# Banded attention in three half-width pieces per query block, with 64x64 tiles for the mixed piece

## The chip, the cores and the metric

One Trainium2 chip, all 8 cores. Each core runs the same program on one of the 8 sequences of the batch. The metric is device time in microseconds of the slowest core.

## The reference

One decoder layer on x of shape (8, 4096, 1024):

```
x = x + 0.5 * SwiGLU_1(RMSNorm(x))
h = RMSNorm(x)
[conv_glu | q | k | v | gate_logits] = h @ W_in
a = ConformerConv(conv_glu)
b = SlidingWindowGQA(q, k, v)          # QK-norm, T5 bias, sinks
x = x + W_out(sigmoid(g_a) * a + sigmoid(g_b) * b)
x = x + 0.5 * SwiGLU_2(RMSNorm(x))
```

The attention is the part that matters here. There are 16 query heads and 4 key heads of width 64. A query sees the keys of its own block of 128 and of the block before, and of those only the ones at a distance of 0 to 127:

```python
dist = qi + BLOCK - kj                       # (128, 256)
in_win = (dist >= 0) & (dist < WINDOW)       # WINDOW = BLOCK = 128
s = q @ k.T / 8 + rel_bias[bucket(dist)]     # masked outside in_win
m = max(max(s), sink);  p = exp(s - m)
p = p / (sum(p) + exp(sink - m));  o = p @ v
```

So of the 128x128 scores against the old block only the part with key index above query index counts, and of those against the new block only the part with key index up to query index. Cut into 64x64 quarters, one quarter of each is empty: old keys 0 to 63 against queries 64 to 127, and new keys 64 to 127 against queries 0 to 63.

## The kernel before

The program is one list of operations for five engines. Each operation has an estimated cost; a planner in the kernel (`Prog.schedule`) places them one after another in time, each on its engine, and so fixes the order of every engine's queue and the PSUM banks of every tile. Ties go to the operation that was written first. A tile of n banks with `keep=k` may be placed on TensorE only if n + k banks are unclaimed at that moment, and starts when its n-th bank is free. Operations on different engines wait for each other by semaphores.

The layer runs in stages: the first feed-forward part, then convolution and gates, then the attention stage, then the second feed-forward part. The attention stage has eight rounds t of 512 tokens. Round t holds `att(t, n)` for four query blocks n, and between them `qkv` for round t+1 and `merge` and `outp` for round t-1, so TensorE has other work between the pieces of attention.

`att` handles a query block in two halves p, each of 8 heads: two key heads i (on 64 rows of the array each) by 4 query heads g. For each p and each role (0 is the old block of keys, 1 the new one):

- `scores`: two matmuls, 64 rows by 128 keys, 512 columns (4 heads by 128 queries), into 2 banks,
- `exp`: two ScalarE activations of 512 columns from PSUM into `et`,
- `pt`: one GpSimd product of 1024 columns with the table `EB`, which holds exp(bias), 0 outside the band,
- `av`: two matmuls of `vb` and two of `ones` (for the sum of the row), 128 rows by 64 columns of weights, 512 moving columns, accumulated over the roles in the 2 banks of tile `bo`.

Then `den` (VectorE adds the sink, ScalarE takes Ln and Exp(-x)) and `o` (VectorE multiplies). All matmuls are issued by the helper at L480, all activations by that at L501, DMAs by L516, transposing DMAs by L513; `pt` is L959, `den` L975, `o` L982. The tables `EB` are loaded as four tiles of 1024 columns after gate steps of the stage before. `et` is a ring of 2, `pt` of 4.

Of the kernel before, what the change touches and what calls it, by code (L numbers as in the profile page):

```python
# [8 lines left out]
F32 = mybir.dt.float32  # L9
# [328 lines left out]
def build():  # L338
# [4 lines left out]
    def din(name, shape, dtype=F32):  # L343
        return nc.dram_tensor(name, shape, dtype, kind="ExternalInput").ap()
# [12 lines left out]
    wo_d = din("wo", [4, 128, 2048])  # L357
    kk_d = din("kk", [8, 128, 768])
    cmask_d = din("cmask", [128, 8])
    eb_d = din("eb", [128, 4096])  # L360
    g1_d = din("g1", [D])
    g2_d = din("g2", [D])
    g3_d = din("g3", [D])
# [49 lines left out]
    toep = [buf("toep%d" % i, 172 + 3 * i, [4, 3, 128], BF16) for i in range(3)]  # L413
    tfB = [buf("tfB%d" % i, [0, 2, 182, 184, 186, 188][i], [T], F32) for i in range(6)]

    EB = [buf("EB%d" % i, [194, 198, 202, 112][i], [D], F32) for i in range(4)]
    hMs = [buf("hM%d" % i, [88, 64][i], [KC, T], BF16) for i in range(2)]
    qns = [buf("qn%d" % i, [96, 206][i], [KC, T], BF16) for i in range(2)]
    kn = buf("kn", 72, [2, 8, 128], BF16)
# [2 lines left out]
    wQ = [buf("wQ%d" % i, [116, 120, 124, 128, 144, 148][i], [KC, 256], BF16) for i in range(6)]  # L422
    sq = [buf("sq%d" % i, 160 + i, [T], BF16) for i in range(3)]
    rs = [buf("rs%d" % i, 163 + 2 * i, [T], F32) for i in range(3)]
    et = [buf("et%d" % i, 169 + 2 * i, [2, T], BF16) for i in range(2)]
    pt = [buf("pt%d" % i, 173 + 2 * i, [2, T], BF16) for i in range(4)]
    tfM = [buf("tfM%d" % i, 182 + 2 * i, [T], F32) for i in range(4)]
    sg = [buf("sg%d" % i, 132 + 2 * i, [T], F32) for i in range(6)]
    xnM = [buf("xnM%d" % i, 104 + 2 * i, [D], BF16) for i in range(2)]
# [78 lines left out]
    def pool(fn, ins, outs, cost, tag=""):  # L508
        return P.add("pool", fn, ins, outs, cost, tag=tag)

    def dma(q, key, out, in_, ins, outs, nbytes, transpose=False, after=(), tag=""):
        if transpose:
            fn = lambda e: e.dma_start_transpose(out=out, in_=in_)  # L513
            cost = 4.8 * nbytes / (T * D * 2)
        else:
            fn = lambda e: e.dma_start(out=out, in_=in_)  # L516
            cost = 0.42 if q == "sp" else 0.7
        o = P.add(q, fn, ins, outs, cost, dma=key, nbytes=nbytes, after=after, tag=tag)
        o.tr = transpose
        o.cast = q == "pool" and nbytes >= 1 << 18  # L520
        return o
# [346 lines left out]
    for step in seq:  # L868
        if step[0] == "glu":
            if ng < 16:  # L870
                load_pair("wG%d" % (ng % 4), wG[ng % 4], wb_d[ng % 8])
                ng += 1
            glu(step[1], step[2])
            if step == ("glu", 0, 6):
                load_hb(4)
                bcast_row("c0", lng, lng_d)
                bcast_row("c1", lnb, lnb_d)
        elif step[0] == "gate":
            if ns < 16:
                load_pair("wS%d" % (ns % 3), wS[ns % 3], wb_d[8 + ns % 8])  # L880
                ns += 1
            m_ = gates(step[1], step[2])
            if step == ("gate", 0, 7):
                for t in range(5, 8):
                    load_hb(t)
            if step in (("gate", 0, 3), ("gate", 0, 5)):
                for j in range(step[2] - 3, step[2] - 1):
                    dma("sp", "eb%d" % j, EB[j].v().ap, eb_d[:, j * D:(j + 1) * D], [], [EB[j].v()], 128 * D * 4, after=[m_])
            if step == ("gate", 0, 7):
                for j in range(4):  # L890
                    act(EB[j].v(), EB[j].v(), AF.Exp, D)
                act(snk.v(), snk.v(), AF.Exp, 8)
            if step == ("gate", 1, 4):
                for j in range(6):
                    load_wq(j, [])
                load_hm(0)
        elif step[0] == "conv":
            conv(step[1], step[2])
        else:
            lnorm(step[1], range(step[2], step[3]))  # L900
# [39 lines left out]
    def att(t, n):  # L940
        o, qn = ob[t % 2], qns[t % 2]
        blk = 4 * t + n
        roles = [1] if blk == 0 else [0, 1]
        for p in range(2):
            bo = bank(2)
            made = []
            for role in roles:
                ks = (blk - 1 + role) % 8
                bs = bank(2, keep=2)
                last_s = mm([PS(bs)],  # L950
                            lambda bs=bs, p=p, ks=ks: [
                                (ps[:, bs.banks[i], :], kn.t[64 * i:64 * i + 64, p, ks, :],
                                 qn.t[64 * i:64 * i + 64, 4 * p:4 * p + 4, 128 * n:128 * n + 128], True, True) for i in range(2)],
                            [kn.v(p, ks), qn.v(slice(4 * p, 4 * p + 4), slice(128 * n, 128 * n + 128))], 0.33, tag="scores")
                e_ = etr.next()
                for i in range(2):
                    act(e_.v(i), PS(bs, i), AF.Exp, T, tag="exp")
                p_ = ptr.next()
                pool(lambda e, e_=e_, p_=p_, j=2 * p + role: e.tensor_tensor(  # L959
                    out=p_.t[:].rearrange("p a n -> p (a n)"), in0=e_.t[:].rearrange("p a n -> p (a n)"), in1=EB[j].t[:], op=ALU.mult),  # L960
                    [e_.v(), EB[2 * p + role].v()], [p_.v()], 2.2, tag="pt")
                made.append((role, ks, p_))
            for role, ks, p_ in made:
                st, sp = role == roles[0], role == roles[-1]

                def mms(bo=bo, p_=p_, ks=ks, st=st, sp=sp, p=p):
                    out = []
                    for i in range(2):
                        out.append((ps[64 * i:64 * i + 64, bo.banks[0], :], vb.t[:, ks, 64 * (2 * p + i):64 * (2 * p + i) + 64], p_.t[:, i, :], st, sp))
                    for i in range(2):  # L970
                        out.append((ps[64 * i:64 * i + 64, bo.banks[1], :], ones.t[:], p_.t[:, i, :], st, sp))
                    return out
                mm([PS(bo)], mms, [p_.v(), vb.v(ks), ones.v()], 0.56, tag="av", after=[last_s])
            d_ = tfMr.next()
            dve(lambda e, v=PS(bo, 1), d_=d_, p=p: e.tensor_tensor(  # L975
                out=d_.t[:].rearrange("p (g q) -> p g q", q=128), in0=v.ap.rearrange("p (g q) -> p g q", q=128),
                in1=snk.t[:, 4 * p:4 * p + 4].rearrange("p (g o) -> p g o", o=1).to_broadcast([128, 4, 128]), op=ALU.add),
                [PS(bo, 1), snk.v()], [d_.v()], T, tag="den")
            act(d_.v(), d_.v(), AF.Ln, T, tag="den")
            act(d_.v(), d_.v(), AF.Exp, T, scale=-1.0, tag="den")  # L980
            ov = o.v(slice(4 * p, 4 * p + 4), slice(128 * n, 128 * n + 128))
            dve(lambda e, v=PS(bo, 0), d_=d_, ov=ov: e.tensor_tensor(  # L982
                out=ov.ap, in0=v.ap.rearrange("p (g q) -> p g q", q=128),
                in1=d_.t[:].rearrange("p (g q) -> p g q", q=128), op=ALU.mult), [PS(bo, 0), d_.v()], [ov], T, tag="o")

    def merge(t, fcs):
        o = ob[t % 2]
# [115 lines left out]
def lay_out(inp):  # L1103
# [18 lines left out]
    for q in range(16):  # L1122
        for b in range(3):
            for r in range(16):
                lag = 16 * b + r - q
                if 0 <= lag <= CW - 1:
                    lags[:, :, q, :, b, r] = dk[CW - 1 - lag].reshape(8, 16, 8).transpose(0, 2, 1)
    eb = np.full((128, 2, 2, 2, 4, 128), -1e4, np.float32)
    bk = np.array([bucket_of(d) for d in range(128)])
    kk, qq = np.meshgrid(np.arange(128), np.arange(128), indexing="ij")  # L1130
    for role in range(2):
        dist = qq + 128 - kk if role == 0 else qq - kk
        ok = (dist >= 0) & (dist < 128)
        for p in range(2):
            for i in range(2):
                for g in range(4):
                    col = a["rel_bias"][bk[np.clip(dist, 0, 127)], (2 * p + i) * 4 + g]
                    eb[:, p, role, i, g, :] = np.where(ok, col, np.float32(-1e4))
    sk = a["attn_sinks"]
    snk = np.zeros((128, 8), np.float32)  # L1140
    for p in range(2):
# [14 lines left out]
        "eb": eb.reshape(128, 4096),  # L1156
# [21 lines left out]
```

How the kernel before makes its waits and increments, by code:

```python
                def body(e):  # L1077
                    for ws, o in lists[name]:
                        for k, v in ws:
                            e.wait_ge(sems[k], v)
                        inst = o.fn(e)
                        inst.then_inc(sems[o.val[0]], 16 if o.dma is not None else 1)
                    if name == "sp":
                        for k, v in fin.items():
                            e.wait_ge(sems[k], v)
```

## Time and profile before

| what | value |
|---|---|
| time, median of 3 runs | 3038.55 us (3031.0 to 3047.01) |
| profiled execution | 3036.41 us |
| its span, slowest core | 3034.8 us |
| spans of the cores | 3018.6 to 3034.8 us |
| granted TensorE clock, mean | 0.996 to 0.998 |
| attention stage, first score matmul to last output matmul | about 1470 to 2138 us |

The span is the time from the first to the last instruction of the slowest core. TensorE appears as PE (matmuls) and PEld (weight loads, which overlap the matmuls), VectorE as DVE, ScalarE as ACT, GpSimd as POOL. The recorded duration of a matmul includes the time to fill and drain the array, so consecutive matmuls overlap in the record, and the distance between two starts is what a matmul costs. `128*64` in a matmul's row is the shape of its tile of the array (rows * columns), `128x512` the output.

### The profile page before, as it was taken

Reading aid. Unit: us, or ns where it says so; the run is one execution under the profiler, and the core shown is the slowest. Engines: PE = TensorE matmul, PEld = TensorE weight load, DVE = VectorE, ACT = ScalarE, POOL = GpSimd, SP = SyncE. Lnnn points to the kernel's source line nnn. Section 1 sums busy time; section 2 is a strip of 40 time slices with the busy share of each in tenths; the row PEclk is TensorE's granted clock in tenths of the full one; section 3 lists DMA queues with packets and bytes.
Section 4 is the critical chain, followed back from the end, with each engine's and each line's share of the span. In section 5 each row is a group of like instructions: output and inputs, shape, how many; then the busy total and the mean of one; then the engine's idle time right before and its main releaser. Section 6 shows DMA issues by size and latency. Waiting matters only on the chain.

```text
span 3034.8 us, 41593 instructions; the slowest of 8 cores (3018.6 to 3034.8 us)
## 1 busy us (share of the span) xinstructions
PE 2973.1 (98%) x14660; PEld 1340.0 (44%) x14660; DVE 1236.7 (41%) x1700; ACT 836.3 (28%) x1482; POOL 743.4 (24%) x655
## 2 busy tenths in 40 slices
PE   6999999999999999999899999999999999999998
PEld 3444444444444454454334434434444444444443
DVE  4323345423344223757444454553323333223333
ACT  4111123211123222414666656642211111111110
POOL 3100012100003434293465555563000000000000
PEclk9999999999999999999999999999999999999999
DMA  7514249513148677967934545689442139332102
GB/s 181 92 23 70 35 115 239 105 21 60 21 100 218 133 181 174 221 121 231 179 81 138 143 140 149 161 194 237 138 90 42 21 69 228 87 63 35 18 1 111
DMA packets 330440, 354.09 MB, mean 117 GB/s; under 512 B 228352, under 2 KB 230400, under 8 KB 330240
## 3 DMA queue, kind: packets, MB, share of 16 engines
q1 hardware_dynamic: 295104, 252.82, 29.7%
q0 software_dynamic: 35136, 98.62, 20.4%
q8 instruction: 124, 2.03, 0.3%
q14 instruction: 76, 0.62, 0.1%
HBM read 294.79 MB, written 117.44 MB: 136 GB/s over the span
## 4 chain that ended last, share of the span: by engine, by line
PE 91%; DMA 3%; DVE 2%; SPq 1%; issue 1%; ACT 1%; POOL 1%; DVEq 0%; ACTq 0%; POOLq 0%
PE ps L480 91%; DMA zsh<-z_s 1%; SPq L513 1%; DMA z_s<-zfm 1%; DVE bst L828 1%; DMA sg<-sig_s 1%; DVE y L836 0%; DMA x<-x 0%; DVE y L838 0%; SPq L516 0%; ACT rs L501 0%; DMA hA<-xn 0%; POOL pt L959 0%; ACT tfM L501 0%; ACT et L501 0%
## 5 line engine op out<-in xcount | busy, mean ns | idle before, releaser
L480 PE MATMUL ps<-hA,wup 128*128 128x512 bf16 x5632 | 1226.7, 379 | 1.4 <-DVE sg L999 0.7
L480 PEld LDWEIGHTS ps<-hA,wup 128*128 128x128 bf16 x5632 | 551.1, 98 | 667.0 <-issue 5.7
L480 PE MATMUL ps<-wdn,hid 128*128 128x512 bf16 x2768 | 605.0, 379 | 0.0
L501 ACT ACTIVATE tfA<-ps 128x512 f32<-128x512 f32 x352 | 209.8, 597 | 1432.9 <-PE ps L480 1430.6
L644 DVE TENSOR_TENSOR hid<-ps,tfA 128x512 bf16<-128x512 f32 x346 | 238.9, 691 | 878.2 <-PE ps L480 867.4
L658 DVE SCALAR_TENSOR_TENSOR x<-ps,x 128x512 f32<-128x512 f32 x512 | 351.4, 690 | 228.9 <-PE ps L480 228.6
L480 PEld LDWEIGHTS ps<-wdn,hid 128*128 128x128 bf16 x2768 | 270.7, 98 | 326.7 <-issue 0.3
L959 POOL TENSOR_TENSOR pt<-et,EB 128x1024 bf16<-128x1024 bf16 x126 | 270.2, 2167 | 136.4 <-ACT et L501 135.0
L480 PE MATMUL ps<-hB,wG 128*128 128x512 bf16 x1024 | 229.2, 379 | 0.0
L480 PE MATMUL ps<-hB,wS 128*128 128x512 bf16 x1024 | 224.0, 379 | 0.0
L501 ACT ACTIVATE tfB<-ps 128x512 f32<-128x512 f32 x192 | 112.0, 595 | 318.8 <-PE ps L480 267.0
L802 POOL TENSOR_TENSOR toep<-kk,cmask_t 128x1536 bf16<-128x1536 bf16 x64 | 174.4, 2746 | 58.6 <-PE ps L480 52.9
L516 POOL DMA_DIRECT2D wup<-w2u x44 | 23.7, 538 | 547.4 <-PE ps L480 463.7
L501 ACT ACTIVATE et<-ps 128x512 bf16<-128x512 f32 x252 | 135.2, 597 | 80.6 <-PE ps L480 75.2
L480 PE MATMUL ps<-hM,wQ 128*128 128x512 bf16 x640 | 152.1, 383 | 1.2 <-ACT rs L501 0.5
L480 PEld LDWEIGHTS ps<-hB,wS 128*128 128x128 bf16 x1024 | 100.0, 98 | 119.4
L999 DVE SCALAR_TENSOR_TENSOR sg<-sg,ps 128x512 f32<-128x512 f32 x128 | 87.5, 685 | 155.0 <-PE ps L480 135.2
L480 PEld LDWEIGHTS ps<-hB,wG 128*128 128x128 bf16 x1024 | 98.7, 98 | 112.0
L480 PE MATMUL ps<-cact,wM 128*128 128x512 bf16 x512 | 122.9, 383 | 2.9 <-DVE sg L999 2.0
L480 PE MATMUL ps<-o,wM 128*128 128x512 bf16 x512 | 121.7, 381 | 0.4 <-ACT et L501 0.3
L1002 POOL TENSOR_TENSOR mg<-sg,sg 128x512 bf16<-128x512 f32 x64 | 81.0, 1270 | 158.5 <-DVE sg L999 144.9
L480 PE MATMUL ps<-wO,mg 128*128 128x512 bf16 x512 | 116.2, 380 | 1.3 <-POOL mg L1002 1.3
(79 smaller groups left out, 1817.1 us busy)
## 6 DMA issues: line engine op xcount, KB each, us to landing
x<-x SPq DMA_DIRECT2D x96, 512.0 KB, 7.8
sig_s<-tfB SPq DMA_DIRECT2D x128, 256.0 KB, 5.0
sg<-sig_s SPq DMA_DIRECT2D x128, 256.0 KB, 3.6
wup<-w1u POOLq DMA_DIRECT2D x44, 512.0 KB, 6.8
wup<-w2u POOLq DMA_DIRECT2D x44, 512.0 KB, 7.4
xM<-x SPq DMA_DIRECT2D x32, 512.0 KB, 5.6
x<-xM SPq DMA_DIRECT2D x32, 512.0 KB, 5.0
out<-x SPq DMA_DIRECT2D x32, 512.0 KB, 3.6
```

The lines of the kernel that those rows point to most:

```text
L480: inst = e.matmul(o, l, r, start=st, stop=sp)
L501: return e.activation(**kw)
L513: fn = lambda e: e.dma_start_transpose(out=out, in_=in_)
L516: fn = lambda e: e.dma_start(out=out, in_=in_)
L644: dve(lambda e, v=PS(bb), tf=tf, hv=hv: e.tensor_tensor(out=hv.ap, in0=v.ap, in1=tf.t[:], op=ALU.mult), [PS(bb), tf.v()], [hv], T)
L658: dve(lambda e, v=PS(b), xv=xv: e.scalar_tensor_tensor(out=xv.ap, in0=v.ap, scalar=0.5, in1=xv.ap, op0=ALU.mult, op1=ALU.add), [PS(b), xv] ...
L802: pool(lambda e, tp=tp, G=G: e.tensor_tensor(out=tp.t[:].rearrange("p g b (r c) -> p (g b r) c", c=8), in0=kk[c % 2].t[:, 192 * G:192 * G ...
L828: dve(lambda e, r=r, j=j, st=st: e.bn_stats(out=st.t[:, 6 * j:6 * j + 6], in_=y.t[:, r, 512 * j:512 * j + 512]), [y.v(r, slice(512 * j, 51 ...
L959: pool(lambda e, e_=e_, p_=p_, j=2 * p + role: e.tensor_tensor(out=p_.t[:].rearrange("p a n -> p (a n)"), in0=e_.t[:].rearrange("p a n -> ...
L999: dve(lambda e, v=PS(b), s_=s_: e.scalar_tensor_tensor(out=s_.t[:], in0=s_.t[:], scalar=1.0, in1=v.ap, op0=ALU.add, op1=ALU.mult), [PS(b), ...
L1002: pool(lambda e, mv=mv, sgs=sgs: e.tensor_tensor(out=mv.ap, in0=sgs[0][0].t[:], in1=sgs[1][0].t[:], op=ALU.add), [sgs[0][0].v(), sgs[1][0] ...
```

## The change

Each query block is cut into halves of 64 queries. Queries 0 to 63 take the whole old block of keys and new keys 0 to 63; queries 64 to 127 take the whole new block and old keys 64 to 127. The two whole pieces are matmuls of 256 columns (4 heads by 64 queries) on tiles as before. The two remaining 64x64 quarters of both key heads form one mixed piece: four matmuls on four 64x64 tiles of the array. The empty quarters are left out. Per (block, p) there are now one `scores` operation into 4 banks (256 of 512 columns used in each), two `exp` of 512 columns and two of 256, three `pt` of 512 columns, and one `av` operation that accumulates queries 0 to 63 in one bank and 64 to 127 in the other, the values in columns 0 to 255 and the sums in 256 to 511. `den` and `o` are done by halves. `EB` is two tiles of 3 x 512, `et` is 2 tiles of 3 x 512, `pt` 3 tiles of 3 x 512.

```diff
-    eb_d = din("eb", [128, 4096])
+    eb_d = din("eb", [128, 3072])
-    EB = [buf("EB%d" % i, [194, 198, 202, 112][i], [D], F32) for i in range(4)]
+    EB = [buf("EB%d" % i, 194 + 6 * i, [3, T], F32) for i in range(2)]
-    et = [buf("et%d" % i, 169 + 2 * i, [2, T], BF16) for i in range(2)]
-    pt = [buf("pt%d" % i, 173 + 2 * i, [2, T], BF16) for i in range(4)]
+    et = [buf("et%d" % i, 169 + 3 * i, [3, T], BF16) for i in range(2)]
+    pt = [buf("pt%d" % i, [175, 178, 112][i], [3, T], BF16) for i in range(3)]
...
-        roles = [1] if blk == 0 else [0, 1]
+        new, old = blk % 8, (blk - 1) % 8
+        lo = 0 if blk else 1
+        mp = slice(None) if blk else slice(0, 64)
+        rows = range(2) if blk else range(1)
+        q0 = 128 * n
         for p in range(2):
+            bs = bank(4, keep=2)
+            keys = [old, new]
+            def scores(bs=bs, p=p):
+                out = []
+                for hf in range(lo, 2):
+                    for i in range(2):
+                        out.append((ps[:, bs.banks[i], 256 * hf:256 * hf + 256], kn.t[64 * i:64 * i + 64, p, keys[hf], :],
+                                    qn.t[64 * i:64 * i + 64, 4 * p:4 * p + 4, q0 + 64 * hf:q0 + 64 * hf + 64], True, True))
+                for i in range(2):
+                    for r in rows:
+                        out.append((ps[64 * r:64 * r + 64, bs.banks[2 + i], 0:256],
+                                    kn.t[64 * i:64 * i + 64, p, keys[1 - r], 64 * r:64 * r + 64],
+                                    qn.t[64 * i:64 * i + 64, 4 * p:4 * p + 4, q0 + 64 * r:q0 + 64 * r + 64], True, True))
+                return out
+            last_s = mm([PS(bs)], scores, kv + [qn.v(slice(4 * p, 4 * p + 4), slice(q0, q0 + 128))], 0.45, tag="scores")
+            e_, p_ = etr.next(), ptr.next()
+            for i in range(2):
+                c = slice(256 * lo, T)
+                ev, pv, bv = e_.v(i, c), p_.v(i, c), EB[p].v(i, c)
+                act(ev, PS(bs, i, lambda a, c=c: a[:, c]), AF.Exp, T - 256 * lo, tag="exp")
+                pool(lambda e, ev=ev, pv=pv, bv=bv: e.tensor_tensor(out=pv.ap, in0=ev.ap, in1=bv.ap, op=ALU.mult),
+                     [ev, bv], [pv], 1.15, tag="pt")
+            for i in range(2):
+                act(e_.v(2, slice(256 * i, 256 * i + 256), p=mp), PS(bs, 2 + i, lambda a: a[mp, 0:256]), AF.Exp, 256, tag="exp")
+            ev, pv, bv = e_.v(2, p=mp), p_.v(2, p=mp), EB[p].v(2, p=mp)
+            pool(lambda e, ev=ev, pv=pv, bv=bv: e.tensor_tensor(out=pv.ap, in0=ev.ap, in1=bv.ap, op=ALU.mult),
+                 [ev, bv], [pv], 1.15, tag="pt")
             bo = bank(2)
-            for role in roles:
-                bs = bank(2, keep=2)
...
+            def mms(bo=bo, p_=p_, p=p):
+                out = []
+                def lhs(w, i, k, rr):
+                    return ones.t[rr, :] if w else vb.t[rr, k, 64 * (2 * p + i):64 * (2 * p + i) + 64]
+                for w in range(2):
+                    for hf in range(lo, 2):
+                        for i in range(2):
+                            out.append((ps[64 * i:64 * i + 64, bo.banks[hf], 256 * w:256 * w + 256], lhs(w, i, keys[hf], slice(None)),
+                                        p_.t[:, i, 256 * hf:256 * hf + 256], w == 0, w == 1 and hf not in rows))
+                for w in range(2):
+                    for i in range(2):
+                        for r in rows:
+                            rr = slice(64 * r, 64 * r + 64)
+                            out.append((ps[64 * i:64 * i + 64, bo.banks[r], 256 * w:256 * w + 256], lhs(w, i, keys[1 - r], rr),
+                                        p_.t[rr, 2, 256 * i:256 * i + 256], w == 0 and r < lo, w == 1))
+                return out
+            mm([PS(bo)], mms, [p_.v(), ones.v()] + [vb.v(k) for k in keys[lo:]], 0.85, tag="av", after=[last_s])
             d_ = tfMr.next()
+            for hf in range(2):
+                dv = d_.v(slice(256 * hf, 256 * hf + 256), f=lambda a: a.rearrange("p (g q) -> p g q", q=64))
+                dve(lambda e, v=PS(bo, hf, lambda a: a[:, 256:512].rearrange("p (g q) -> p g q", q=64)), dv=dv, p=p: e.tensor_tensor(
+                    out=dv.ap, in0=v.ap, in1=snk.t[:, 4 * p:4 * p + 4].rearrange("p (g o) -> p g o", o=1).to_broadcast([128, 4, 64]), op=ALU.add),
+                    [PS(bo, hf), snk.v()], [dv], 256, tag="den")
             act(d_.v(), d_.v(), AF.Ln, T, tag="den")
             act(d_.v(), d_.v(), AF.Exp, T, scale=-1.0, tag="den")
+            for hf in range(2):
...
+                dve(lambda e, v=PS(bo, hf, lambda a: a[:, 0:256].rearrange("p (g q) -> p g q", q=64)), dv=dv, ov=ov: e.tensor_tensor(
+                    out=ov.ap, in0=v.ap, in1=dv.ap, op=ALU.mult), [PS(bo, hf), dv], [ov], 256, tag="o")
```

The operations that go: the estimates given to the planner were 0.33 for each of two `scores`, 0.56 for each of two `av` and 2.2 for each of two `pt`.

## Rows read from the trace of the kernel before

**Rows 1.** The page, busy time and share of the span, per engine.

```profile
PE 2973.1 (98%) x14660; PEld 1340.0 (44%) x14660; DVE 1236.7 (41%) x1700; ACT 836.3 (28%) x1482; POOL 743.4 (24%) x655
```

**Rows 2.** Windows: each engine's busy us (instructions), granted clock, DMA share, GB/s.

```profile
1500.00:1520.00 20.00, 18.96 (x103) 7.24 (x102) 9.66 (x15) 16.36 (x31) 9.17 (x5) 1.00 0.72 124
1520.00:1540.00 20.00, 17.91 (x96) 6.54 (x94) 8.08 (x12) 17.20 (x33) 17.75 (x9) 1.00 0.00 1
1600.00:2000.00 400.00, 399.81 (x2040) 160.26 (x2041) 199.11 (x289) 243.51 (x469) 225.01 (x124) 1.00 0.55 145
2000.00:2040.00 40.00, 35.36 (x165) 13.05 (x164) 21.42 (x25) 18.09 (x37) 27.74 (x18) 0.91 0.98 249
```

**Rows 3.** Waits in the attention stage: us in total, times, longest.

```profile
PE ps L480 <- POOL pt L959: 5.0, 3, 3.3
```

**Rows 4.** Waits of TensorE from 1600 to 2000 us.

```profile
PE ps L480 <- ACT et L501: 0.2, 1, 0.2
```

**Rows 5.** Groups of instructions in the attention stage, shapes apart.

```profile
L959 POOL TENSOR_TENSOR pt<-et,EB 128x1024 bf16<-128x1024 bf16 x126 | 270.2, 2167 | 136.4 <-ACT et L501 135.0 <-ACT ms L501 0.8 <-issue 0.2
L501 ACT ACTIVATE et<-ps 128x512 bf16<-128x512 f32 x252 | 135.2, 597 | 80.6 <-PE ps L480 75.2 <-POOL pt L959 5.3
...
L480 PE MATMUL ps<-pt,vb 128*64 128x512 bf16 x252 | 51.4, 404 | 5.5 <-POOL pt L959 5.0 <-ACT rs L501 0.6
...
L480 PE MATMUL ps<-qn,kn 64*128 64x512 bf16 x250 | 44.4, 386 | 4.0 <-DVE qn L928 2.8 <-ACT et L501 0.8 <-DVE sg L999 0.5
...
L975 DVE TENSOR_TENSOR tfM<-ps,snk_t 128x512 f32<-128x512 f32 x64 | 43.8, 685 | 28.7 <-PE ps L480 28.7
```

**Rows 6.** Timeline of TensorE's matmuls: start, duration, engine, line, operation.

```profile
1702.71 0.39 PE L480 MATMUL ps<-qn,kn 64*128 64x512 bf16 x2
1703.03 1.05 PE L480 MATMUL ps<-wQ,hM 128*128 128x256 bf16 x8
1704.01 0.41 PE L480 MATMUL ps<-pt,vb 128*64 128x512 bf16 x2
1704.25 0.38 PE L480 MATMUL ps<-pt,ones 128*64 128x512 bf16 x2
1704.56 0.39 PE L480 MATMUL ps<-qn,kn 64*128 64x512 bf16 x2
...
1714.21 1.89 PE L480 MATMUL ps<-o,wM 128*128 128x512 bf16 x8
1715.94 1.89 PE L480 MATMUL ps<-cact,wM 128*128 128x512 bf16 x8
```

**Rows 7.** Timeline of weight loads: first the pair, then its second load alone.

```profile
1530.83 0.13 PEld L480 LDWEIGHTS ps<-pt,ones 128*64 128x64 bf16 x2
...
1530.85 0.11 PEld L480 LDWEIGHTS ps<-pt,ones 128*64 128x64 bf16 x1
```

**Rows 8.** Work of other sizes: 256 columns on VectorE, products, the mask table.

```profile
L1002 POOL TENSOR_TENSOR mg<-sg,sg 128x512 bf16<-128x512 f32 x63 | 79.8, 1270 | 157.2 <-DVE sg L999 143.7 <-PE ps L480 13.6
...
L938 DVE CAST vb<-ps 128x256 bf16<-128x256 f32 x28 | 11.9, 424 | 37.0 <-PE ps L480 37.0
...
L501 ACT ACTIVATE EB<-EB x4: 1039/1052/1057, 1081.4 to 1141.0; 128x1024 f32<-128x1024 f32 x4
```

**Rows 9.** Timeline of ScalarE and VectorE behind the matmuls of group 6.

```profile
1703.55 1.08 ACT L501 ACTIVATE et<-ps 128x512 bf16<-128x512 f32 x2
...
1710.02 0.69 DVE L982 TENSOR_TENSOR o<-ps,tfM 128x512 bf16<-128x512 f32 x1 [0.89 <-ACT tfM L501]
```

**Rows 10.** Timeline of GpSimd and of TensorE at the stage's exit.

```profile
2006.06 0.59 POOL L516 DMA_DIRECT2D wup<-w2u  x1 [12.01 <-DMA hA<-xn]
...
2010.13 0.41 PE L480 MATMUL ps<-pt,vb 128*64 128x512 bf16 x2 [3.29 <-POOL pt L959]
```

More of the change, by code:

```diff
@@ L886, in build @@
             if step in (("gate", 0, 3), ("gate", 0, 5)):
-                for j in range(step[2] - 3, step[2] - 1):
-                    dma("sp", "eb%d" % j, EB[j].v().ap, eb_d[:, j * D:(j + 1) * D], [], [EB[j].v()], 128 * D * 4, after=[m_])
+                j = (step[2] - 3) // 2
+                dma("sp", "eb%d" % j, EB[j].v().ap, eb_d[:, j * 1536:(j + 1) * 1536].rearrange("p (a n) -> p a n", n=T), [], [EB[j].v()],
+                    128 * 1536 * 4, after=[m_])
             if step == ("gate", 0, 7):
-                for j in range(4):
-                    act(EB[j].v(), EB[j].v(), AF.Exp, D)
+                for j in range(2):
+                    for i in range(3):
+                        act(EB[j].v(i), EB[j].v(i), AF.Exp, T)
                 act(snk.v(), snk.v(), AF.Exp, 8)
@@ L942, in att @@
         blk = 4 * t + n
-        roles = [1] if blk == 0 else [0, 1]
-        for p in range(2):
-            bo = bank(2)
-            made = []
-            for role in roles:
-                ks = (blk - 1 + role) % 8
-                bs = bank(2, keep=2)
[L950 to L967, printed above, removed]
-                    for i in range(2):
[L969 to L973, printed above, removed]
-            d_ = tfMr.next()
[L975 to L978, printed above, removed]
@@ new lines, in att @@
+        new, old = blk % 8, (blk - 1) % 8
[3 more added lines that the diff above has]
+        q0 = 128 * n
+        for p in range(2):
+            bs = bank(4, keep=2)
[12 more added lines that the diff above has]
+                return out
+            kv = [kn.v(p, k) for k in keys[lo:]]
+            last_s = mm([PS(bs)], scores, kv + [qn.v(slice(4 * p, 4 * p + 4), slice(q0, q0 + 128))], 0.45, tag="scores")
[11 more added lines that the diff above has]
+                 [ev, bv], [pv], 1.15, tag="pt")
+            bo = bank(2)
+            def mms(bo=bo, p_=p_, p=p):
[8 more added lines that the diff above has]
+                for w in range(2):
+                    for i in range(2):
+                        for r in rows:
[4 more added lines that the diff above has]
+            mm([PS(bo)], mms, [p_.v(), ones.v()] + [vb.v(k) for k in keys[lo:]], 0.85, tag="av", after=[last_s])
+            d_ = tfMr.next()
+            for hf in range(2):
[3 more added lines that the diff above has]
+                    [PS(bo, hf), snk.v()], [dv], 256, tag="den")
@@ L979, in att @@
             act(d_.v(), d_.v(), AF.Ln, T, tag="den")
             act(d_.v(), d_.v(), AF.Exp, T, scale=-1.0, tag="den")
[L981 to L984, printed above, removed]
+            for hf in range(2):
+                dv = d_.v(slice(256 * hf, 256 * hf + 256), f=lambda a: a.rearrange("p (g q) -> p g q", q=64))
+                ov = o.v(slice(4 * p, 4 * p + 4), slice(q0 + 64 * hf, q0 + 64 * hf + 64))
+                dve(lambda e, v=PS(bo, hf, lambda a: a[:, 0:256].rearrange("p (g q) -> p g q", q=64)), dv=dv, ov=ov: e.tensor_tensor(
+                    out=ov.ap, in0=v.ap, in1=dv.ap, op=ALU.mult), [PS(bo, hf), dv], [ov], 256, tag="o")
@@ L1128, in lay_out @@
     eb = np.full((128, 2, 2, 2, 4, 128), -1e4, np.float32)
+    ebx = np.zeros((128, 2, 3, 2, 4, 64), np.float32)
     bk = np.array([bucket_of(d) for d in range(128)])
@@ L1138, in lay_out @@
                     eb[:, p, role, i, g, :] = np.where(ok, col, np.float32(-1e4))
+    for p in range(2):
+        for i in range(2):
+            ebx[:, p, i, 0] = eb[:, p, 0, i, :, :64]
+            ebx[:, p, i, 1] = eb[:, p, 1, i, :, 64:]
+            ebx[:64, p, 2, i] = eb[:64, p, 1, i, :, :64]
+            ebx[64:, p, 2, i] = eb[64:, p, 0, i, :, 64:]
     sk = a["attn_sinks"]
@@ L1155, in lay_out @@
         "cmask": np.repeat(np.eye(8, dtype=np.float32), 16, axis=0),
-        "eb": eb.reshape(128, 4096),
+        "eb": ebx.reshape(128, 3072),
         "g1": a["ffn1_norm"], "g2": a["mix_norm"], "g3": a["ffn2_norm"],
```

## The prediction

> **What bounds the kernel now.** I read the shares of each engine first: TensorE is busy 98% of the span, and no other engine comes near [rows 1]. Then the windows over the attention stage (about 1470 to 2138 us), since the diff touches nothing else of weight [rows 2]. In the long middle, 1600 to 2000 us, TensorE is never without a record, while ScalarE has 244 us of work in 400 and GpSimd 225. Only the entry (1520 to 1540) and the exit (2000 to 2040) leave TensorE short. The waits say the same: in the middle TensorE waits 0.2 us in all [rows 4]; over the whole stage its largest wait is 5.0 us, for the mask product `pt` [rows 3]. So through most of the stage a microsecond that leaves TensorE is a microsecond of the end, and one that leaves ScalarE or GpSimd is worth nothing.
>
> Busy time hides one thing, which the timeline shows [rows 6]: what counts is the distance from start to start. Eight ordinary 512-column matmuls take 1.73 us (1714.21 to 1715.94), 0.216 each. A pair of `scores` matmuls on two half-height tiles takes 1702.71 to 1703.03, 0.32: one stream of 0.216, since the two run side by side, and 0.10 for going back to the full array. The eight 256-column matmuls behind it take 0.98, that is 8 times 0.109 and again 0.10 for going to the half-width tiles of `av`. The two `vb` matmuls take 0.24, a stream and 0.024 more; the two `ones` matmuls 0.31, a stream and 0.10. So each change of tile shape costs 0.10 us, in either direction. Counting the changes of shape through the whole stage gives 404, 12 of them in the 20 us from which group 6 is taken.
>
> What attention costs TensorE now: 126 score pairs at 0.216 = 27.2 us, 126 `av` operations at 0.24 + 0.216 = 57.5 us (the counts are those of [rows 5], two instructions to a pair; one score pair lies ahead of that window), 404 changes at 0.10 = 40.4 us. Together 125 us.
>
> **The change, part by part.** *Streams.* One (block, p) now has in `scores` two pairs of 256 columns and four 64x64 tiles of 256 columns; in `av` four pairs and twice four tiles. If four quarter tiles run side by side as two halves do, that is 3 + 6 = 9 streams of 0.109 = 0.98 us. No row shows four tiles at once. The nearest is two.
>
> *Weight loads.* After a change of shape the tiles start one behind another: the second of two half-width loads starts 0.02 behind the first (1530.83, 1530.85) [rows 7], which is also the 0.024 by which the `vb` pair is longer than its stream. I take 0.025 per load, so a first group of four starts 3 x 0.025 = 0.075 late at its last tile, and a first pair 0.024. A second group (the `ones` one) finds its weights loaded: four loads are 0.10, a stream 0.109, just enough. Per (block, p): 0.024 + 2 x 0.075 = 0.17, so 1.155 us with the streams. 62 such and two short ones of the first block (six streams, about 0.73) make 73 us, against 27.2 + 57.5 = 84.7: 11.6 us less. Bounds of this term: loads on different rows of the array may go side by side, as the two `scores` tiles all but start together, and then a group of four costs 0.025 in place of 0.075, 18 us less in all; or four tiles go only two at a time, and three streams more, 0.33 x 64 = 21 us, make it 9 us more.
>
> The row and the Trainium skill differ here. "TensorE: Matmul & The Clock Gate", section "Measured speedup vs the span model", gives about 4 ns per further tile; by that the groups of four would start 0.012 late and not 0.075, and this term would be some 8 us better. The trace shows 24 ns for half-width tiles, and I stay with it.
>
> *Changes of shape.* `scores` goes full, 64-row, 64x64, full: three. `av` goes full, 64-column, 64x64, full: three. 64 x 6 = 384 if each stands alone. Before, 252 operations could have made 504 and made 404, because some stood side by side; there are now half as many, so less meets. I take 350, 35 us, 5.4 us less; the ends are 384 (2 less) and 320 (8 less).
>
> *The other engines.* ScalarE: four `exp` of 597 ns become two of 597 and two of 256 columns. From 512 to 1024 columns an activation goes from 597 to 1052 ns [rows 5, 8], 0.89 a column, so 256 take about 0.37: 0.45 us less per (block, p), 29 us in all. GpSimd: two products of 2.15 us become three of half the size, between 1.08 (half of it) and 1.27 (the 512-column `mg` row): 0.5 to 1.1 us less each, 30 to 70 in all. VectorE: `den` and `o` are each halved into two; 424 ns for 256 columns against 685 for 512 [rows 5, 8], 0.16 more each, 21 us in all. None of the three sets the end in the middle, where they are busy half to three fifths of the time, so these count as nothing there. If that cover were gone, ScalarE and GpSimd would still only gain. At the entry they do pace TensorE: ScalarE is busy 17 and GpSimd 18 of 20 us, and TensorE short [rows 2]. The first eight (block, p) take 3.6 us of ScalarE and 4 to 8 of GpSimd with them; I take 3 us from the entry, with 0 and 6 as the ends.
>
> *One wait in place of two.* The first half of `av` used to go after one product; now `av` waits for the third. Behind it on TensorE's queue stand merge, output and projection matmuls, and behind those VectorE. The planner counts 1.15 us a product. At 1.08 TensorE never waits; at 1.27 the third is 0.36 us late, at most 23 us over 64. But it counts 0.45 for `scores` and 0.85 for `av`, where the terms above give 0.32 + 0.075 + 0.3 and 0.65 + 0.1 + 0.3, so TensorE reaches `av` later than planned by at least as much. I take nothing.
>
> *Banks.* `scores` takes four banks and leaves two: six of eight must be free, where four had to be. It holds them through four `exp`, about 2.5 us (two took to 1704.63, 1.9 us [rows 9]). But the `av` pair of banks, now held from 1704.01 to the end of `o` at 1710.71, 6.7 us, opens about one product, 2.15 us, later, since both halves go at once. Bank time per (block, p) stays near 20 us, against some 73 on offer (eight banks, 64 pieces in about 590 us, so 9.2 us each). I take nothing; see the second rival. *The mask table* is 1.5 MB in two loads in place of 2 MB in four, in the stage before, where nothing waits for it: nothing.
>
> **Sum.** 11.6 + 5.4 + 3 = 20 us. The profiled execution took 3036.4 us, 1.6 around its span of 3034.8, and is 2.1 below the median of 3038.6. 3036.4 - 20 = 3016.4; against the median 3018.6. I say 3019.
>
> **Rivals.** *Quarter tiles go two at a time.* Either the array serves only two moving streams, or the four weight loads are slower than a stream. For it: nothing here shows four, and the loads need 0.10 of 0.109. Against: two tiles of either shape run fully side by side. Three streams more make +21 us: 3040. The Trainium skill has a rule to this effect ("TensorE: Matmul & The Clock Gate", section "LDWEIGHTS"): columns divided by 1.2 GHz, 53 ns for 64, so 0.21 for four; by the rule the result would be the same 3040. The trace's 25 ns speaks against it.
>
> *Six free banks.* The score operation can't be placed while one `av` pair and two other tiles are open. TensorE then fills up with projection and merge work, and when that has run out it waits; the next product, `o` and merge come late. For it: at the entry, where filler is short, TensorE lacks 3 us in 40. Against: in the middle there are over 14 us of other TensorE work to two (block, p), 2 x 9.2 less twice the 2.0 of attention. If the whole stage went like 1500 to 1540, 8% of 600 us is +46: 3065. It decides from 0.31 us of waiting per (block, p) on, which is 20 us over 64.
>
> *The gain is larger.* Loads of four go side by side and the entry runs without a wait: 20 + 7 + 3: 3009.
>
> *The exit eats it.* At 2006 us a GpSimd weight load had waited 12 us for a transpose, the products stood behind it, and TensorE waited 3.3 us [rows 10] and ran at a granted 0.91 [rows 2]. A new plan may make or lose one such stall, 5 to 10 us: 3026.
>
> **How the numbers follow.** Forecast 0.47 (3012 to 3023), larger gain 0.15, exit 0.13, two at a time 0.13, banks 0.12. This kernel's runs tell 0.5%, 15 us, from no change; that bound lies at 3023.4. Faster: the first two but for 0.05, and a little of the exit: 0.60. Same: the rest of the exit, most of two at a time, some of banks: 0.26. Slower: most of banks, the tail of two at a time: 0.14. The range for 8 in 10 reaches from the larger gain to two at a time with a stall on top: 3005 to 3043.
>
> **What would show it.** Start to start, four 64x64 matmuls of 256 columns take 0.11, plus 0.075 behind a change of shape; 0.22 would show two at a time. `scores` about 0.7 us with its three changes, `av` about 1.05. Changes of shape near 350. Products near 1.1 us. In the middle TensorE still without waits. A round of four blocks some 2 us shorter. The prediction is wrong if TensorE waits for `et`, `pt` or `o` in the middle, or if a change into 64x64 costs well over 0.10.

## The result, and where the time went

The changed kernel takes 0.9977 of the time of before, 95% interval 0.9968 to 0.9985: 7 us of 3037 faster (medians 3028.6 against 3047.0 over all 21 runs of each; the ratio leaves out runs that another state of the chip disturbed, of which before had more). The forecast was 3019, 20 us less, with a range up to 3043. The time went the forecast way, by about a third of the forecast size; the gain is measurable, and inside the 0.5% that was to count as no change.

The page of the changed kernel, its line for TensorE:

```profile
PE 2960.6 (98%) x15416; PEld 1365.8 (45%) x15416; DVE 1243.8 (41%) x1828; ACT 812.8 (27%) x1488; POOL 692.5 (23%) x721
```

Against [rows 1] the busy time is 12.5 us less, and 756 matmuls more. The windows, at the places of [rows 2]:

```profile
1500.00:1520.00 20.00, 16.81 (x131) 7.63 (x129) 8.99 (x18) 14.56 (x30) 10.13 (x10) 0.95 0.68 126
1520.00:1540.00 20.00, 17.52 (x99) 7.41 (x99) 6.37 (x14) 12.86 (x26) 10.16 (x10) 0.79 0.00 1
1600.00:1960.00 360.00, 357.76 (x2315) 161.58 (x2313) 189.39 (x337) 211.74 (x433) 176.20 (x150) 1.00 0.55 151
2000.00:2040.00 40.00, 33.00 (x190) 13.82 (x190) 17.79 (x30) 12.51 (x30) 21.84 (x19) 0.87 0.82 229
```

TensorE's busy time is less at the entry (16.8 and 17.5 of 20 us against 19.0 and 17.9) and at the exit (33.0 against 35.4 of 40), and its granted clock fell there: 0.79 in 1520 to 1540, where it was 1.00 before. In the middle it is short by 2.2 us in 360, where before it was short by 0.2 in 400. ScalarE has less to do in all of these windows and GpSimd in all but the first (10.1 us against 9.2), so the amount of their work is not what holds TensorE back.

Timeline of TensorE, one `av` operation and one `scores` operation:

```profile
1579.85 0.41 PE L480 MATMUL ps<-pt,vb 128*64 128x256 bf16 x4
1580.09 0.39 PE L480 MATMUL ps<-pt,ones 128*64 128x256 bf16 x4
1580.41 0.30 PE L480 MATMUL ps<-pt,vb 64*64 64x256 bf16 x4
1580.54 0.28 PE L480 MATMUL ps<-pt,ones 64*64 64x256 bf16 x4
1580.75 1.90 PE L480 MATMUL ps<-o,wM 128*128 128x512 bf16 x8
...
1584.31 0.63 PE L480 MATMUL ps<-qn,kn 64*128 64x256 bf16 x8
1584.87 1.05 PE L480 MATMUL ps<-wQ,hM 128*128 128x256 bf16 x8
```

This answers to [rows 6]. In `av` the four `vb` matmuls on half-width tiles take 0.24 (two streams of 0.109 and 0.024), the four `ones` ones 0.32 (two streams, 0.10 for the next shape), the four `vb` ones on 64x64 tiles 0.13, one stream and 0.024, and the four `ones` ones 0.21, a stream and 0.10. So four quarter tiles run side by side. `scores` takes 0.56: 0.32 for two pairs and a change, 0.24 for the four tiles (0.109 + 0.024) and a change. All of `av` is 0.90 us and all of `scores` 0.56, without the change into them.

Groups of instructions in the stage, as in [rows 5]:

```profile
L973 POOL TENSOR_TENSOR pt<-et,EB 128x512 bf16<-128x512 bf16 x124 | 144.4, 1185 | 168.6 <-ACT et L501 168.3
...
L501 ACT ACTIVATE et<-ps 128x512 bf16<-128x512 f32 x124 | 67.3, 592 | 61.1 <-PE ps L480 61.1
...
L1003 DVE TENSOR_TENSOR tfM<-ps,snk_t 128x256 f32<-128x256 f32 x128 | 48.3, 418 | 47.5 <-PE ps L480 47.3
...
L501 ACT ACTIVATE et<-ps 128x256 bf16<-128x256 f32 x128 | 42.5, 392 | 0.6 <-PE ps L480 0.6
```

A product is 1.19 us, an activation of 256 columns 0.39, `den` of 256 columns 0.42 each: the sizes that were forecast (1.08 to 1.27, 0.37, 0.42).

What was not forecast is how TensorE waits. Its timeline at the entry and at the exit, with two rows of the other engines at the first wait (in brackets the idle time ahead and what ended it):

```profile
1513.27 2.28 POOL L973 TENSOR_TENSOR pt<-et,EB 128x512 bf16<-128x512 bf16 x2 [9.24 <-ACT et L501]
1515.51 1.16 POOL L978 TENSOR_TENSOR pt<-et,EB 128x512 bf16<-128x512 bf16 x1
1515.98 0.75 DVE L930 SCALAR_TENSOR_TENSOR qn<-ps,qkg_t,rs 128x512 bf16<-128x512 f32 x1 [0.86 <-ACT rs L501]
...
1514.42 0.63 PE L480 MATMUL ps<-qn,kn 64*128 64x256 bf16 x8
1516.92 0.41 PE L480 MATMUL ps<-pt,vb 128*64 128x256 bf16 x4 [1.87 <-DVE qn L930]
...
1517.82 0.86 PE L480 MATMUL ps<-qn,kn 64*128 64x256 bf16 x8
1520.17 0.64 PE L480 MATMUL ps<-pt,vb 128*64 128x256 bf16 x4 [1.49 <-POOL pt L978]
...
1521.74 5.12 PE L480 MATMUL ps<-hM,wQ 128*128 128x512 bf16 x16
1526.79 0.41 PE L480 MATMUL ps<-pt,vb 128*64 128x256 bf16 x4
...
2033.36 0.62 PE L480 MATMUL ps<-qn,kn 64*128 64x256 bf16 x8
2035.99 0.63 PE L480 MATMUL ps<-qn,kn 64*128 64x256 bf16 x8 [2.01 <-ACT et L501]
2038.62 0.97 PE L480 MATMUL ps<-qn,kn 64*128 64x256 bf16 x8 [2.00 <-ACT et L501]
```

And its waits over the entry (first two) and the exit (last two): us in total, times, longest:

```profile
PE ps L480 <- DVE qn L930: 5.0, 3, 2.8
PE ps L480 <- POOL pt L978: 1.5, 1, 1.5
...
PE ps L480 <- ACT et L501: 4.5, 3, 2.0
PE ps L480 <- DVE xM L1049: 3.0, 1, 3.0
```

The view names `qn` for the wait of `av` at 1516.92, but that is the name of whatever ended last: `qn` ended at 1516.73, the third product (L978) at 1516.67. `av` doesn't read `qn`, and in the order that the planner in the kernel fixes it depends on no `qn`, by data or by bank; it depends on the third product, as it does at 1520.17. So both waits are for products, 3.4 us together, and they are late because `scores` was: GpSimd had been idle for 9.2 us before it got the first of them. (Of the 5.0 us that the list above puts down to `qn`, 2.8 are the wait for the first `q` and `k` of the stage, which is there before the change too.) Between the two waits the clock had gone to 1.2 GHz (the eight matmuls at 1517.82 are on record for 0.86 us, those at 1514.42 for 0.63), and it was still there behind them: the 16 matmuls at 1521.74 took 5.05 us to the next start, against 3.45 at 2.4 GHz.

At the exit three `scores` operations stand in a row, 2.6 us apart; the second and the third wait 2.0 us each for `et`, which no `scores` reads. It is the four `exp` of the one before, which give its four banks back. The product chain is no part of that. The 3.0 us for `xM` are a matmul of `merge` that gets the bank of an output tile; the VectorE addition that empties that bank had itself waited for a load of x.

How late `scores` is at the entry can be read from the first `scores` of the second round: it starts 54.2 us after the first of the stage in the kernel before (1524.97) and 61.8 after it in the changed one (1534.20).

To sum this up over cores I counted the matmul records between the first `scores` and the last output matmul: each stream at 0.216 or 0.109 us, tiles side by side once; each change of shape at 0.10; the rest is what is left of the stage. In run 5 three cores are used, else the six whose records are complete; the figures are medians over them:

```
kernel                        stage  streams  changes  rest  at 1.2 GHz  first scores to end
before                        659.6    597.1      404  22.0         5.1               1556.7
changed                       652.2    577.4      369  37.9        23.9               1549.1
1 before, six banks           675.3    592.0      417  41.6        20.5               1577.6
2 changed, scores in two      641.5    577.4      381  26.0         3.4               1538.5
3 changed, no reserve         649.9    577.4      375  35.0         6.8               1546.9
4 changed, estimate 0.47      653.8    577.4      369  39.5        23.9               1550.8
5 plain, before               655.8    597.1      404  18.3         3.4               1552.9
6 plain, changed              649.4    577.4      369  35.1        23.9               1546.4
7 plain, av in two            642.5    568.8      389  34.8        23.9               1548.2
8 plain, seven banks          645.9    568.6      369  40.4        30.7               1551.5
9 plain, scores in two        640.6    577.4      381  25.1         3.4               1537.6
10 plain, two and estimates   643.1    577.4      385  27.2         6.8               1540.1
```

(In us; changes as a count; runs 1 to 10 are the experiments below. Where streams differ from the kernel's own 597 or 577, matmuls of the next stage moved across the last output matmul; the last column is free of that.) The change took 19.7 us of streams and 3.5 of changes of shape away, and gave 15.9 back in the rest.

The same count by parts of the stage; the middle is the 360 us before the last projection. Each cell has the rest, then in it TensorE's idle time between records, then the time at 1.2 GHz:

```
kernel                       entry               middle            exit
before                  12.4   7.9   3.4     2.9  0.2  0.0     6.1   3.9   1.7
changed                 19.7  10.6  13.7     6.2  1.1  0.0    11.8   7.0  10.2
2 scores in two         12.1   7.1   3.4     7.3  1.5  0.0     6.6   5.0   0.0
```

So the rest grew by 7.3 us at the entry, 3.3 in the middle and 5.7 at the exit. (Medians, so the parts don't add up exactly to the line above.) At the entry and the exit together TensorE's idle time grew by 5.8 us only; its time at 1.2 GHz grew by 18.8.

### The profile page after: what moved, and what is told of

Its sections match the earlier page's. It is cut to its first block, busy times and chain, and to the rows that moved or that the text cites. A ratio compares the mean times of both kernels' runs of the same rounds, so it can differ in the third digit from the quotient of the medians.

```text
span 3025.8 us, 43181 instructions; the slowest of 8 cores (3010.8 to 3025.8 us)
## 1 busy us (share of the span) xinstructions
PE 2960.6 (98%) x15416; PEld 1365.8 (45%) x15416; DVE 1243.8 (41%) x1828; ACT 812.8 (27%) x1488; POOL 692.5 (23%) x721
## 4 chain that ended last, share of the span: by engine, by line
PE 86%; DMA 5%; DVE 3%; SPq 3%; issue 2%; ACT 1%; POOL 0%; DVEq 0%; ACTq 0%; POOLq 0%
PE ps L480 86%; SPq L516 1%; DMA zsh<-z_s 1%; SPq L513 1%; DMA z_s<-zfm 1%; DVE bst L828 1%; DMA x<-x 1%; DMA xM<-x 1%; DVE y L836 1%; DVE y L838 1%; DMA sig_s<-tfB 0%; ACT et L501 0%; DVE zfm L770 0%; DMA wup<-w1u 0%; DMA x<-xM 0%
## 5 line engine op out<-in xcount | busy, mean ns | idle before, releaser
L973 POOL TENSOR_TENSOR pt<-et,EB 128x512 bf16<-128x512 bf16 (+1 forms) x128 | 147.0, 1169 | 196.4 <-ACT et L501 196.1
L501 ACT ACTIVATE et<-ps 128x256 bf16<-128x256 f32 (+1 forms) x256 | 104.4, 489 | 61.7 <-PE ps L480 61.7
```

Of the source, the lines that this page charges most:

```text
L501: return e.activation(**kw)
L973: pool(lambda e, ev=ev, pv=pv, bv=bv: e.tensor_tensor(out=pv.ap, in0=ev.ap, in1=bv.ap, op=ALU.mult), [ev, bv], [pv], 1.15, tag="pt")
```

## The experiments

Three theories. **Banks:** a `scores` operation that needs six of eight banks starts late, because tiles of projection and of `av` are still open, and TensorE runs out of other work. **Products:** it is the one `av`, which waits for the third product. **Luck of the plan:** every new order moves the time by as much.

**1. The kernel before, with six unclaimed banks asked for.**

```diff
-                bs = bank(2, keep=2)
+                bs = bank(2, keep=4)
```

> The kernel before, its score tiles of two banks asking for four more unclaimed banks in place of two, so six of eight as in the changed kernel; nothing else is changed. Bank theory (the changed kernel loses its gain because a score operation needs six unclaimed banks, so that it starts late and TensorE runs out of other work at the entry and the exit of the stage): slower than before by 4 to 12 us, with TensorE's idle time and half-clock time up at the entry and the exit, and nothing lost from 1600 to 1950. Product theory (it loses it because av waits for the third product): within 2 us of before. Plan-luck theory (any new order moves the time by some us): anything within 4 us of before, either way.

Ratio to before 1.0055 (1.0034 to 1.0075), 17 us slower, 20.9 by the table. Its windows, entry and exit:

```profile
1500.00:1520.00 20.00, 17.41 (x96) 6.78 (x94) 8.10 (x14) 14.45 (x27) 10.62 (x6) 1.00 0.83 147
1520.00:1540.00 20.00, 17.08 (x88) 6.44 (x90) 6.09 (x10) 15.04 (x28) 12.89 (x8) 0.91 0.00 1
...
2040.00:2100.00 60.00, 52.87 (x253) 19.75 (x251) 31.36 (x40) 29.25 (x56) 36.66 (x23) 0.94 0.80 196
```

At 1500 to 1540 TensorE is busy 34.5 us against 36.9 in [rows 2], and the clock is down. The second round's `scores` come 60.6 us after the first of the stage, where the kernel before has 54.2. So one number in the planner, with no instruction changed, costs the kernel before nearly the whole forecast gain. The expectation was 4 to 12 us. The largest wait is for the products, 8.3 us in 11 against 5.0 in 3 [rows 3], though products and `av` are those of the kernel before: when `scores` is late, its products are. Of the 19.6 us more rest, 4.0 are a single wait for a weight load of the next stage and 2.5 two waits for `cact`, which the new order brought with it and which I put down to no bank; and the middle lost 1.3 where nothing was expected. So the sign and the place are the bank theory's, and a third of the size is, by this count, luck of the plan.

**2. The changed kernel, scores as two operations of two banks.** The estimates are 0.28 and 0.17 us, together the 0.45 of the one operation.

```diff
-            bs = bank(4, keep=2)
+            bs = bank(2, keep=2)        # whole pieces, two exp, two products
...
+            bs = bank(2, keep=2)        # mixed piece, two exp, third product
```

> The changed kernel, its score operation written as two operations with two banks each (the whole pieces, then the mixed piece), so each needs four unclaimed banks as before; products and av as in the changed kernel. Bank theory: 6 to 12 us faster than the changed kernel, so 13 to 20 us under before (ratio 0.993 to 0.996), waits at entry and exit back at or under those of before. If other work slips between the two, each pair has one more change of tile shape, at most 0.1 us x 64 = 6 us. Product theory: no better than the changed kernel (ratio 0.9977), since av still waits for the third product. Plan luck: within 4 us of the changed kernel.

Ratio 0.9942 (0.9918 to 0.9966): 18 us faster than before, 11 faster than the changed kernel, as the bank theory had it. Windows, and TensorE's waits at the exit:

```profile
1500.00:1520.00 20.00, 19.38 (x157) 8.80 (x155) 9.57 (x22) 15.60 (x32) 10.88 (x10) 1.00 0.85 153
1520.00:1540.00 20.00, 17.99 (x147) 8.20 (x147) 9.98 (x22) 16.19 (x34) 15.06 (x14) 1.00 0.01 2
...
2000.00:2040.00 40.00, 37.54 (x274) 16.00 (x271) 22.94 (x44) 19.74 (x44) 33.39 (x29) 1.00 0.80 212
...
PE ps L480 <- POOL mg L1027: 0.9, 2, 0.6
PE ps L480 <- DVE sg L1024: 0.8, 2, 0.5
PE ps L480 <- POOL pt L975: 0.5, 1, 0.5
```

The clock is at 1.00 in all of them, the exit is busy 37.5 us of 40, and the waits for `et` there are gone. The second round's `scores` come after 47.2 us, and the entry and the exit have the rest of the kernel before; the middle has not (table by parts). The 12 more changes of shape are the price of the split. Products and `av` are as in the changed kernel, and TensorE's waits for products fall all the same, from 4.5 us to 1.5. This does not yet exclude the product theory, since earlier scores make earlier products; experiment 7 does.

**3. Four banks, no reserve.** `bank(4, keep=2)` becomes `bank(4, keep=0)`.

> The changed kernel with a score operation that needs four unclaimed banks and leaves none (it asked for two more): the reserve is gone, the claim of four at once stays. Bank theory, if the reserve of two is what hurts: 4 to 8 us faster than the changed kernel. If the four at once are what hurts: within 3 us of it, and clearly slower than the split. Product theory: no better than the changed kernel.

0.9966 (0.9950 to 0.9983): 3 us under the changed kernel by the ratios, 2.2 by the table, well over the split. The time at 1.2 GHz went to 6.8 us, but the wait moved: scores now go sooner (the second round's after 52.5 us), TensorE waits 2.4 us for `vb` casts and 2.7 for `o`, whose tiles hold banks, 3.6 for products and 3.3 for the bank behind `xM`, and the rest in the middle is 9.7 us, against 6.2 in the changed kernel. That is the second of the two outcomes expected: it is the claim of four at once, more than the reserve.

**4. Control: the estimate for scores 0.47 in place of 0.45.**

> The changed kernel with the planner's estimate of a score operation at 0.47 in place of 0.45 and nothing else: a control that only stirs the order. Bank and product theories: within 2 us of the changed kernel (ratio 0.997 to 0.9985). Plan-luck theory: it moves by 3 us or more, and then differences of that size in the other runs say nothing.

0.9965 (0.9948 to 0.9982). By the ratio that is 3.6 us under the changed kernel, outside the 2 us that were expected, by the table 1.7 us over it; the intervals overlap, and the time at 1.2 GHz is the same. So under 4 us nothing can be told by one run here, and the 11 and 17 us above are larger than that. It is one control, which stirs the order little, and it bounds luck only of this kind.

**5 to 8. With plain DMAs.** These kernels and the next two leave out all transpositions by DMA: a plain DMA of the same bytes takes their place.

```diff
-            fn = lambda e: e.dma_start_transpose(out=out, in_=in_)
+            fn = lambda e: e.dma_start(out=out, in_=src_)      # same bytes, same tile
```

> The kernel before with every transposing DMA replaced by a plain DMA of the same bytes into the same tile, so the data are not transposed (left out: all transpositions by DMA); the planned order of all engines is that of the kernel before. It is the base for the three beside it. Expected: TensorE's matmuls of the attention stage cost the same (0.216 a stream, 0.10 a change of shape), the stage as long as before or up to 10 us shorter, since SyncE and GpSimd no longer wait on transposes at the exit.

> The changed kernel with the same replacement. If its lost gain comes from the planned order and not from transposes that come in at another moment, it stands to the plain before as the changed kernel to before: 5 to 11 us faster, with TensorE's waits for et at the exit and the half-clock stretches at entry and exit as there. If transposes were what ate the gain, 15 to 22 us faster than the plain before.

> The plain changed kernel with its av operation written as two: the whole pieces, which wait for two products, then the mixed piece, which waits for the third; scores stay in one operation with four banks. Product theory: 5 to 10 us faster than the plain changed kernel. Bank theory: attention stage within 4 us of it, waits at entry and exit as there; where other work slips between the two, one more change of tile shape each.

> The plain changed kernel with a score operation that needs seven of eight unclaimed banks in place of six. Bank theory: slower than the plain changed kernel by 5 us or more, so at or above the plain before. Product theory and plan luck: within 4 us of the plain changed kernel.

Ratios to before: 0.9963 (0.9950 to 0.9977), 0.9945 (0.9929 to 0.9962), 0.9949 (0.9928 to 0.9970) and 0.9969 (0.9950 to 0.9988). The plain changed kernel stands to the plain before as 0.9982, 5.5 us, and by the table 6.5, within the 5 to 11 of the first outcome expected; its 23.9 us at 1.2 GHz are those of the changed kernel. So the transposes did not eat the gain either; the plain base lost its own stall at the exit (rest 18.3 against 22.0), which is the one of [rows 10]. TensorE's waits at the exit, `av` in one operation:

```profile
PE ps L480 <- ACT et L501: 4.5, 3, 2.0
```

and in two:

```profile
PE ps L480 <- ACT et L501: 2.1, 4, 1.0
PE ps L480 <- POOL pt L977: 1.3, 2, 0.8
```

The same over 1500 to 1545, `av` in one operation (first four) and in two:

```profile
PE ps L480 <- DVE qn L934: 1.9, 1, 1.9
PE ps L480 <- ACT et L501: 1.1, 1, 1.1
PE ps L480 <- DVE o L1015: 1.0, 2, 0.6
PE ps L480 <- POOL pt L982: 0.9, 1, 0.9
...
PE ps L480 <- DVE o L1010: 4.0, 2, 2.1
PE ps L480 <- ACT et L501: 2.5, 2, 1.3
```

In one operation the waits put down to `qn` and `pt` are those of `av` for its third product, as above. In two they are gone. By the order that the planner fixes, 4.6 us of waits for banks stand in their place (`scores` 2.1 and 1.2, `av` 1.3); the other 2.0 are a projection's own, for `sq`. At the exit the waits for `et` are half as long, others for products have come, there are 20 more changes of shape, and from the first scores to the end it is 1.8 us slower. The product theory asked for 5 to 10 us less: it falls. The wait for the third product is where the late scores show, not what makes them late. Seven banks of eight make it 7 us slower than six by the ratios and 5.1 by the table, and put the second round's `scores` at 65.3 us, where the plain changed kernel has 61.3: as the bank theory has it.

**9 and 10. Scores in two, and estimates from the trace.**

> The plain kernel (transposing DMAs replaced by plain ones of the same bytes, so the data are not transposed) with the scores in two operations of two banks, as base for the one beside it. Bank theory: 8 to 14 us faster than the plain changed kernel, so a ratio to before of 0.990 to 0.9925.

> The same, and the planner's estimates for TensorE set to what the trace of the changed kernel shows for a stream with its change of shape and late first tile: whole scores 0.35 (was 0.28), mixed scores 0.24 (0.17), av 1.00 (0.85). If too low estimates leave TensorE waiting in the middle (its rest there is 7 us in 390 where the kernel before has 3.7), 2 to 5 us faster than the one beside it; if they don't matter, within 3 us of it.

0.9907 (0.9886 to 0.9928) and 0.9915 (0.9899 to 0.9931). The split is worth 11.5 us here too (0.9962 of the plain changed kernel), 8.8 by the table. Larger estimates change nothing that can be told; by the table they cost 2.5 us. That the estimates of TensorE's work are too low is not what leaves it waiting.

## Why the prediction was wrong

**What bounds the kernel: right in the main.** Five rounds of the middle took 389 us in place of 400, 2.1 a round less, and 2 were forecast. The number is luck in part: streams and changes of shape fell by nearly 3 us a round, and a quarter of it was lost again. The sign of being wrong that the prediction named, waits for `et`, `pt` or `o` in the middle, did show, at 2.0 us in all.

**Streams: right; the late tiles were put too dear, by 6.3 us.** 9 streams of 0.109 in place of 6 of 0.216, four tiles side by side. The term was 11.6 us; measured are 19.7 less for streams and some 1.8 more for late first tiles (three times 0.025 per (block, p) against twice 0.024), so 17.9. The failed reading was that of [rows 7]: I took the 0.02 between two loads for the time of a load, in series. That pair came to an array that had been waiting (0.58 us, for `rs`). In the running order the loads of all tiles of a group start within 0.01 us, and a group comes 0.024 late with two tiles and with four: the four `vb` matmuls at 1580.41 show 0.13. The Trainium skill has 4 ns per further tile ("TensorE: Matmul & The Clock Gate", section "Measured speedup vs the span model"). The trace agrees on the starts: the records of four 64x64 matmuls lie together in 0.30 us, and one alone takes 0.297 in the mean. The 0.024 behind a change of shape is not in it. By the 4 ns the term would have been some 19.6, an estimate, within 2 us of what came; I had weighed it and set it aside on two rows.

**Changes of shape: right.** 369 for 350, 3.5 us for 5.4. A change into 64x64 costs the 0.10 of the others.

**Entry: wrong in sign.** I took 3 us of gain because ScalarE and GpSimd have less to do. They do (ScalarE 14.6 and 12.9 us of 20 against 16.4 and 17.2, GpSimd 20.3 of 40 against 26.9), but `scores` starts late there for want of banks, and TensorE waits for its products (3.4 us) and for banks. The time it is short grew from 3.1 to 5.7 us in 1500 to 1540, with the clock down besides.

**Banks: the step that failed.** It was costed at nothing, by bank time: some 20 us per (block, p) of 73. That average is about right and beside the point. What counts is whether six banks are unclaimed at one moment, and with one `av` pair and two other tiles open they are not, which is how the rival put it. The rival had the mechanism with its place and price (46 us if the whole stage went like the entry) and a chance of 0.12. It was half of the case: the middle is covered by other work for the most part, and the entry and the exit are not. The rest of the stage grew by 15.9 us, 14 of them beyond the late tiles. The split gives back 11.9, all of it at the entry and the exit. Up to 3.0 of that are the wait behind `xM`, which is gone there and which no claim of `scores` explains; in the plain kernels, which do not have it, the split gives back 10.0 of rest. So the step that was costed at nothing is worth some 9 to 12 us. Of the 13.0 us more rest at the entry and the exit, 5.8 are idle time on record (a little less than the waits cost, since a matmul's record runs on past the start of the next). The clock is at most 9.4: 18.8 us more at 1.2 GHz, which cost no more than half of themselves. The 3.3 us in the middle the split does not give back; about 1 of them is late tiles.

**One wait in place of two: right in the sum.** `av` did wait for its third product, 3.4 us at the entry and 1.1 in the middle, but taking that wait away gains nothing (experiment 7).

**Exit.** The rival blamed a GpSimd load behind a transpose. The stall of [rows 10] is gone in the changed kernel, and others came in its place: 4.5 us of `scores` for banks and the 3.0 behind `xM`.

The sum as it was: 17.9 + 3.5 less, 14 more, 7.4 in all. The forecast had 11.6 + 5.4 + 3. So two terms missed in opposite ways, and it is luck that the time still fell: with the streams as small as forecast nearly nothing would have been left. Experiment 2, 18 us under before, is what the change is worth without the claim of four banks at once; it beats both kernels.

Open: how the growth at the entry and the exit divides between waits and clock is bounded by these counts, not measured apart, since no run has the waits at the full clock. What took the 2 us of the middle beyond the late tiles was not tested. The split of `av` and the seven banks were tried with plain DMAs alone, and both splits in one kernel have no measured time.

## What to carry to other kernels

When an operation is made to take more of a pooled resource at once, don't cost it by the average use of the pool. Ask at which moments that many are free together, and what else the engine has to do until then: where there is none, at a stage's entry and exit, the wait comes out in full, and here it took the clock with it, which may have cost more than the waiting. The wait need not be on record where the claim is: here part of it stands at `av`, for products that were late because `scores` was. Merging two claims into one operation looks free in the instruction count; written as two operations with the old claim, the same work gave two and a half times the gain.

## What the runs showed of the hardware

Four 64x64 matmuls of 256 columns, with four different moving operands, take one stream of 0.109 us, with 0.024 more behind a change of shape, as two half-width ones do (0.13 at 1580.41). A change between two of the shapes 128x128, 64x128, 128x64 and 64x64 costs 0.10 us, in either direction; every pair occurs in these traces, both ways. The Trainium skill has it in words and without a price: changing the tiling mode drains the array ("TensorEngine Tiling (Array Packing)", section "Key Properties"). The traces agree in so far as each change costs time; that it is a drain no row shows. With 6 changes per (block, p) they are 0.6 us beside 0.98 of streams, more than a third of the attention's time on TensorE.
